# Another order of the work in a recurrent mixer: gate branch, conv tiles, scans and the split weights

### What is the reference?

```python
h = h + 0.5 * swiglu(rmsnorm(h, ffn_norm[0, 0]), ...)       # "FFN of the prefix"
hn = rmsnorm(h, mix_norm[0])
xb, yb = split(hn @ w_in, 2)                                # conv branch, gate branch
xc = conv_b + sum(xpad[:, k:k + S] * conv_w[k] for k in range(4))
r, i = sigmoid(xc @ gate_w + gate_b)                        # in 4 blocks of 256 channels
log_a = -8.0 * r * softplus(-a_param)
a = exp(log_a);  u = sqrt(1 - exp(2 * log_a)) * (i * xc)
hseq = scan(a, u)                                           # h[t] = a[t] * h[t-1] + u[t]
h = h + (hseq * gelu(yb)) @ w_out
...                                                         # FFN, shared K/V, FFN, attention, FFN, final norm
```

### What does the change do?

In the mixer the gate branch (`YB` blocks, their Gelu and their turning) moves from between conv tiles 1 and 2 to between the third and last gates (turned behind the last gates). The conv tiles 2 and 3 come right behind tile 1, and all eight conv weight blocks share two split slots instead of four. VectorE works conv tile 6 ahead of the second scans and tile 7 ahead of the third; the gained band (`band_g`) is made behind conv tile 7. Each scan's band columns are copied out (`y_f32`), and the products with the gate follow in three pieces behind the last gated inputs. For tiles 4 to 7 the squared decay is made on VectorE. In the first stage the constants of the recurrence are made at tile 6 instead of tile 0, and the sum of the squares over the partitions stands in the middle of weight block 3 instead of behind block 1.

```diff
@@ block numbers of the weight stream
-XB = [LRU0 + n for n in (0, 1, 10, 11, 13, 14, 16, 17)]
-YB = [LRU0 + 2 + n for n in range(DT)]
-GATE = [LRU0 + n for n in (12, 15, 18, 19)]
+XB = [LRU0 + n for n in (0, 1, 2, 3, 5, 6, 8, 9)]
+YB = [LRU0 + 11 + n for n in range(DT)]
+GATE = [LRU0 + n for n in (4, 7, 10, 19)]
+SQUARED_ON_DVE = (4, 5, 6, 7)
-for late, same in ((6, 4), (7, 5)):
-    W_SLOT[XB[late]] = W_SLOT[XB[same]]
+for t in range(2, DT):
+    W_SLOT[XB[t]] = W_SLOT[XB[t - 2]]
-        Y_PIECES = tuple(slice(t, t + 2) for t in range(0, DT, 2))
+        Y_PIECES = (slice(0, 4), slice(4, 6), slice(6, 8))
-        gate_tok = sq[:, :, :].rearrange("p a s -> p (a s)")
+        gate_tok = band_g[:, :, :].rearrange("p k t -> p (k t)")
@@ ScalarE
-                    if n == 0:
+                    if n == PARTS[0][1]:
                         act.wait_ge(lru_const, 2)
...
                 if t >= 4 and g == 0:
-                    act.wait_ge(y_product, (t - 4) // 2 + 1)
+                    act.wait_ge(lru_banded, t - 3)
...
                 for dst, fn, row in ((th[:, t % 2, :], ACT.Tanh, 10), (asq[t], ACT.Exp, 3), (r, ACT.Exp, 11)):
+                    if row == 3 and t in SQUARED_ON_DVE:
+                        continue
...
             first_tap(1)
-            act.wait_ge(rs_ready, 1)
-            act.wait_ge(w_used, YB[-1] + 1)
-            for half in range(2):
-                nc.scalar.activation(gate_tok[...], bank[half][:, :], ACT.Gelu_apprx_tanh, ...)
             first_tap(2)
+            round_weights(XB[2])
             first_tap(3)
+            round_weights(XB[3])
             gate(0, 0)
...
             gate(1, 3)
+            first_tap(6)
             roots_m2(1)
-            first_tap(6)
             first_tap(7)
...
             roots_m2(2)
+            act.wait_ge(rs_ready, 1)
+            act.wait_ge(w_used, YB[-1] + 1)
+            for half in range(2):
+                nc.scalar.activation(gate_tok[...], bank[half][:, :], ACT.Gelu_apprx_tanh, ...)
             gate(3, 0)
@@ VectorE
-                    if n == 0:
+                    if n == PARTS[0][1]:
                         lru_constants()
...
-            wait_left(dve, 2)
-            dve.wait_ge(band_copied, 1)
-            nc.vector.tensor_tensor(band_g[:, :, :], h_band[:, :, :], vec[...], ALU.mult).then_inc(band_gained, 1)
-            split_weights(DOWN1[-1] + DT - 2)
-            split_weights(DOWN1[-1] + DT - 1)
...
+            def gain_band():  
...
+                if t in SQUARED_ON_DVE:
+                    dve.wait_ge(lru_decay, DECAYS[t + 1])
+                    nc.vector.tensor_tensor(asq[t], lru_r[:, t % 4, :], lru_r[:, t % 4, :],
+                                            ALU.mult).then_inc(lru_squared, 1)
...
+                    dve.wait_ge(lru_scanned, t + 1)
+                    nc.vector.tensor_scalar(y_f32[:, t, :], lru_r[:, t % 4, columns(BAND)], 1.0, None,
+                                            ALU.mult).then_inc(lru_banded, 1)
...
             drain_conv_input(2)
+            split_weights(XB[2])
             conv(2)
             drain_conv_input(3)
+            split_weights(XB[3])
             conv(3)
-            recurrence_inputs(0)
             gated_inputs(0)
             scans(0)
-            product(0)
...
-            recurrence_inputs(1)
             gated_inputs(1)
-            scans(1)
-            product(1)
             drain_conv_input(6)
             conv(6)
+            scans(1)
             drain_conv_input(7)
             conv(7)
-            recurrence_inputs(2)
+            gain_band()
             gated_inputs(2)
             scans(2)
+            gated_inputs(3)
+            product(0)
+            product(1)
+            scans(3)
             product(2)
-            recurrence_inputs(3)
-            gated_inputs(3)
-            scans(3)
-            product(3)
@@ TensorE
+            def sum_between(k):
+                if k == DT // 2:
+                    sum_prefix_squares(0)
...
-                    ring_group(b, DT, hgv_hi, hgv_lo, lambda k: pe.wait_ge(hg_split, k + 1))
-                    if b == 1:
-                        sum_prefix_squares(0)
+                    ring_group(b, DT, hgv_hi, hgv_lo, sum_between if b == 3 else lambda k: pe.wait_ge(hg_split, k + 1))
...
-            conv_inputs(1)
-            pe.wait_ge(band_gained, 1)
-            for k in range(DT):
-                whole_block(YB[k], 1, k, DT, band_g, bank[0:2], HALF, None)
-            conv_inputs(2)
-            turn_gate(0)
-            turn_gate(1)
-            conv_inputs(3)
+            for t in range(1, 4):
+                conv_inputs(t)
...
             gates(2)
+            pe.wait_ge(band_gained, 1)
+            for k in range(DT):
+                whole_block(YB[k], 1, k, DT, band_g, bank[0:2], HALF, None)
             gates(3)
+            turn_gate(0)
+            turn_gate(1)
...
-            project(0, y_f32, lambda k: pe.wait_ge(y_product, k // 2 + 1))
+            project(0, y_f32, lambda k: pe.wait_ge(y_product, max(1, k // 2)))
```

More of the change, by code:

```diff
@@ L95 @@
 LRU_CONST_STEPS = 27
+SQUARED_ON_DVE = (4, 5, 6, 7)
+DECAYS = [sum(2 if n in SQUARED_ON_DVE else 3 for n in range(t)) for t in range(DT + 1)]
 SPLITS = [*range(LRU0), *XB]
 W_SLOT = {b: n % RING for n, b in enumerate(SPLITS)}
-for late, same in ((6, 4), (7, 5)):
-    W_SLOT[XB[late]] = W_SLOT[XB[same]]
+for t in range(2, DT):
+    W_SLOT[XB[t]] = W_SLOT[XB[t - 2]]
 SPLIT_BEHIND = {b: max((n for n in SPLITS if n < b and W_SLOT[n] == W_SLOT[b]), default=b - RING) for b in SPLITS}
@@ L107 @@
 RAW_PLACES = {"early": [(-1, N_BLOCKS)] * RAW_EARLY, "more": [(-1, N_BLOCKS)] * 3,
-              "first": [(-1, until) for until in (LRU0 + 2, XB[3] + 1, LRU0 + 2, XB[3] + 1, XB[3] + 1, XB[5] + 1,
+              "first": [(-1, until) for until in (LRU0 + 2, XB[3] + 1, XB[3] + 1, XB[3] + 1, XB[3] + 1, XB[5] + 1,
                                                   XB[3] + 1, XB[5] + 1, LRU0 + 2)],
@@ L332, in trunk_program @@
         lru_scanned = sem("lru_scanned")
+        lru_banded = sem("lru_banded")
+        lru_squared = sem("lru_squared")
         gelu_done = sem("gelu_done")
@@ L610, in _ @@
             first_tap(1)
-            act.wait_ge(rs_ready, 1)
-            act.wait_ge(w_used, YB[-1] + 1)
-            for half in range(2):
-                nc.scalar.activation(gate_tok[:, half * S:(half + 1) * S], bank[half][:, :], ACT.Gelu_apprx_tanh,
-                                     scale=rs[:, 0:1]).then_inc(gelu_done, 1)
             first_tap(2)
+            round_weights(XB[2])
             first_tap(3)
+            round_weights(XB[3])
             gate(0, 0)
@@ L642, in _ @@
             roots_m2(2)
+            act.wait_ge(rs_ready, 1)
+            act.wait_ge(w_used, YB[-1] + 1)
+            for half in range(2):
+                nc.scalar.activation(gate_tok[:, half * S:(half + 1) * S], bank[half][:, :], ACT.Gelu_apprx_tanh,
+                                     scale=rs[:, 0:1]).then_inc(gelu_done, 1)
             gate(3, 0)
@@ L892, in _ @@
             add_square(1, DT - 1)
-            wait_left(dve, 2)
-            dve.wait_ge(band_copied, 1)
-            nc.vector.tensor_tensor(band_g[:, :, :], h_band[:, :, :],
-                                    vec[:, V_MIX:V_MIX + DT].unsqueeze(2).broadcast_to([P, DT, BAND]),
-                                    ALU.mult).then_inc(band_gained, 1)
-            split_weights(DOWN1[-1] + DT - 2)
-            split_weights(DOWN1[-1] + DT - 1)
             dve.wait_ge(ms_summed, 1)
@@ L904, in _ @@
             invert(1)
+            def gain_band():
+                wait_left(dve, 2)
+                dve.wait_ge(band_copied, 1)
+                nc.vector.tensor_tensor(band_g[:, :, :], h_band[:, :, :],
+                                        vec[:, V_MIX:V_MIX + DT].unsqueeze(2).broadcast_to([P, DT, BAND]),
+                                        ALU.mult).then_inc(band_gained, 1)
             def drain_conv_input(t):
@@ L923, in conv, with recurrence_inputs @@
                         ALU.mult, ALU.add).then_inc(conv_step if k < CONV - 1 else conv_done, 1)
[L925 to L936, removed]
+            def recurrence_inputs(t):
+                if t >= 2:
+                    dve.wait_ge(lru_u, t - 1)
+                if t in SQUARED_ON_DVE:
+                    dve.wait_ge(lru_decay, DECAYS[t + 1])
+                    nc.vector.tensor_tensor(asq[t], lru_r[:, t % 4, :], lru_r[:, t % 4, :],
+                                            ALU.mult).then_inc(lru_squared, 1)
+                    dve.wait_ge(lru_squared, SQUARED_ON_DVE.index(t) + 1)
+                else:
+                    dve.wait_ge(lru_decay, DECAYS[t] + 2)
+                nc.vector.scalar_tensor_tensor(m2[t], asq[t], 1.0, th[:, t % 2, :], ALU.add,
+                                               ALU.mult).then_inc(lru_m2, 1)
+                dve.wait_ge(lru_decay, DECAYS[t + 1])
```

(17 more changed lines are left out.)

### Where does the old version spend its time?

How to read it: one execution, slowest core, us unless ns; L and a number is a source line. 1 busy time by engine, 2 the same in 40 slices (tenths; PEclk the granted TensorE clock), 3 DMA queues, 4 the chain that set the end, 5 groups by cost and what they waited for, 6 DMA issues and landing times.

```text
span 808.4 us, 7704 instructions; the slowest of 8 cores (802.9 to 808.4 us)
## 1 busy us (share of the span) xinstructions
PE 761.4 (94%) x3074; PEld 490.6 (61%) x3074; DVE 259.5 (32%) x377; ACT 216.5 (27%) x305; POOL 164.6 (20%) x80
## 2 busy tenths in 40 slices
PE   3899999999999999999999977999999999999975
PEld 2678788888888888878666633444644343643311
DVE  3773212433211443433925665000011212411102
ACT  4633222223221322234325692100100001320001
POOL 0155354444444444433000000000000000000000
PEclk9999999999999999999999988999999999999999
DMA  8973333322332321121882686888999999999994
GB/s 241 333 249 131 105 130 105 105 90 93 105 105 78 105 79 62 70 84 48 275 286 89 212 259 207 275 295 299 298 294 304 330 336 318 342 306 338 319 342 165
DMA packets 47603, 165.74 MB, mean 205 GB/s; under 512 B 6224, under 2 KB 6352, under 8 KB 47568
## 3 DMA queue, kind: packets, MB, share of 16 engines
q1 hardware_dynamic: 46320, 163.99, 61.6%
q10 hardware_dynamic: 1248, 1.25, 0.6%
HBM read 164.96 MB, written 0.26 MB: 204 GB/s over the span
## 4 chain that ended last, share of the span: by engine, by line
PE 87%; DMA 6%; DVE 2%; ACT 2%; issue 2%; SPq 1%; DVEq 0%
PE bank L1296 17%; PE bank L1224 16%; PE bank L1226 16%; PE bank L1225 16%; PE bank L1271 9%; PE bank L1283 5%; PE bank L1322 4%; DMA raw_act<-weights_dram 2%; DMA raw_ring<-weights_dram 2%; DMA raw_early<-weights_dram 2%; PE bank L1367 1%; PE bank L1368 1%; PE bank L1337 1%; SPq L448 1%; DVE sqsum L794 1%
## 5 line engine op out<-in xcount | busy, mean ns | idle before, releaser
L1224 PE MATMUL bank<-hg_hi,w_hi 128*128 128x512 f32 x416 | 165.2, 397 | 16.4 <-DVE w_lo L400 14.4
L1225 PE MATMUL bank<-hg_lo,w_hi 128*128 128x512 f32 x416 | 163.3, 393 | 0.0
L1226 PE MATMUL bank<-hg_hi,w_lo 128*128 128x512 f32 x416 | 163.1, 392 | 0.0
L1224 PEld LDWEIGHTS bank<-hg_hi,w_hi 128*128 128x128 f32 x416 | 78.9, 190 | 34.2 <-issue 16.1
L400 POOL TENSOR_TENSOR w_lo<-raw_early,w_hi 128x1024 fp32r<-128x1024 f32 x30 | 74.7, 2493 | 119.0 <-ACT w_hi L490 119.0
L1225 PEld LDWEIGHTS bank<-hg_lo,w_hi 128*128 128x128 f32 x416 | 78.8, 190 | 17.3 <-issue 1.0
L1226 PEld LDWEIGHTS bank<-hg_hi,w_lo 128*128 128x128 f32 x416 | 79.0, 190 | 16.6
L400 POOL TENSOR_TENSOR w_lo<-raw_first,w_hi 128x1024 fp32r<-128x1024 f32 (+1 forms) x27 | 62.8, 2326 | 77.6 <-ACT w_hi L490 77.6
L465 POOL TENSOR_TENSOR rs<-mean_sq,minus_half 128x1 f32<-128x1 f32 x6 | 3.3, 549 | 346.3 <-DVE mean_sq L1057 333.4
L1224 PE MATMUL bank<-act_hi,w_hi 128*128 128x512 f32 x176 | 68.7, 391 | 1.3 <-DVE act_lo L871 1.3
L810 DVE TENSOR_TENSOR tmp<-bank,rstd 128x512 f32<-128x512 f32 x44 | 30.1, 690 | 119.8 <-PE bank L1226 119.7
(11 more groups left out here) (227 smaller groups left out, 865.3 us busy)
## 6 DMA issues: line engine op xcount, KB each, us to landing
raw_early<-weights_dram SPq DMA_DIRECT2D x90, 512.0 KB, 6.1
raw_act<-weights_dram SPq DMA_DIRECT2D x48, 512.0 KB, 11.1
raw_ring<-weights_dram SPq DMA_DIRECT2D x41, 512.0 KB, 9.1
raw_hg<-weights_dram SPq DMA_DIRECT2D x40, 512.0 KB, 9.5
raw_more<-weights_dram SPq DMA_DIRECT2D x30, 512.0 KB, 9.5
raw_first<-weights_dram SPq DMA_DIRECT2D x25, 512.0 KB, 3.6
h<-weights_dram SPq DMA_DIRECT2D x24, 512.0 KB, 16.1
raw_first<-weights_dram SPq DMA_DIRECT2D x8, 384.0 KB, 16.8
```

The source lines that it names most:

```text
L1224: nc.tensor.matmul(dst, hi, x_hi[:, k, :], start=(k == 0), stop=False)
L1225: nc.tensor.matmul(dst, hi, x_lo[:, k, :], start=False, stop=False)
L1226: mm = nc.tensor.matmul(dst, lo, x_hi[:, k, :], start=False, stop=(k == k_tiles - 1))
```

### How long did it take before?

| what | value |
|---|---|
| time, median | 806.7 us |
| profiled execution: its own time, span of its slowest core (3) | 810.6 us, 808.4 us |
| TensorE busy | 761.4 us (94%) |
| VectorE, ScalarE, GpSimd busy | 259.5, 216.5, 164.6 us |
| granted TensorE clock 445-465, 465-485, 485-505, 505-520 us | 1.00, 0.83, 0.83, 1.00 |
| granted TensorE clock 48-52, 52-56, 56-60, 60-65 us | 1.00, 0.77, 0.80, 1.00 |
| TensorE's wait for the last product (`sq`, L961), once | 4.4 us |
| TensorE's wait for the sum of squares (`sqsum`, L794), once | 1.5 us |
| share of DMA time 425-445, 520-600, 680-740 us | 0.19, 0.90, 1.00 |

### What happened to the run time?

The kernel now needs 4.1% more time.

| | before | after |
|---|---|---|
| time of the profiled execution | 810.6 us | 839.14 us |
| its span, slowest core | 808.4 us (core 3) | 836.9 us (core 5) |
| mean granted TensorE clock of the cores | 0.987 to 0.991 | 0.949 to 0.952 |
| TensorE, VectorE, ScalarE, GpSimd busy | 761.4, 259.5, 216.5, 164.6 us | 788.8, 260.5, 213.6, 164.6 us |

The kernel became slower: 839.86 us median, ratio 1.0406 with a 95% interval from 1.0361 to 1.0451. The medians over all executions (819.35 and 839.86 us) do not give that ratio, because it compares fast executions only: two of the four of the kernel before took 832.0 and 853.02 us and are left out, and in later executions of it such times went with one to three pairs of cores at a mean granted clock near 0.955 or lower, the others at 0.99.

What follows compares the result with a forecast made beforehand. The prediction took TensorE to bound the time where the change acts, with the weight stream following it. From 806.7 us, the front's +4.5 and the mixer's -1 gave 810 us, range 802 to 816.

Steps and rivals of the forecast that it cites:

- The front: First stage: the later sum of squares delays Silu and weight block 4, TensorE idles 8 us; net +4.5 us, clock included.
- The order of VectorE: Mixer: VectorE makes the gained band at about 456 us, third gates end near 450; 6 us idle in place of 5.43.
- The mixer: Gate branch moved ahead of the last gates, another 4 us idle before the first product; sum -1 us, between -5 and +3.
- What the mixer gains or loses reaches the end: Behind the mixer: the weight stream follows TensorE, so the mixer's change, forecast at -1 us, reaches the end.
- The way to the other side: Mixer: band gained before the third gates end, TensorE never idles there, 12 us won, 799 us; no separate chance given.

### Why was the prediction wrong?

The prediction said 810 us (802 to 816), from a front that costs 4.5 us and a mixer that gains 1. The kernel took 839.86 us, 1.0406 times the time before. **Main cause:** TensorE now idles 5.5 us ahead of the gate branch, starts it out of that idle stretch, and some microseconds after its return to full clock the granted clock falls to 0.81 and stays there for about 160 us of dense work, on nearly every core (15 of 16 pairs of cores over four executions). Moving one line, so that VectorE makes the gained band before conv tile 6 and TensorE never waits for it, gave 805.7 us (ratio to before 0.9982); putting one wait back on TensorE in that kernel, 5.6 us of idle, gave 839.57 us. In the old order 6.83 us of idle ahead of the gate branch, where it used to stand, brought the fall on four of eight cores of one execution.

Point by point:

- **The front, +4.5 us: right.** The sum of the squares in the middle of weight block 3 was to delay root, reciprocal, first drain, Silu and weight block 4, and idle TensorE 8 us; the trace has 7.7 us idle and the mixer reached 4.0 us later (393.56 us against 389.59). With the front put back as before the changed kernel took 834.31 us, 5.5 less; with the band made early and no 0.81 on any core, putting it back gave 800.41 us against 805.11. So 4.0 to 5.5 us.
- **The order of VectorE (gained band ready near 456 us, 6 us idle ahead of the gate branch in place of 5.43 us ahead of the last gates): right in its times.** The idle stretch was 5.5 us and the band was made at 458.39 to 459.62 us, which is the forecast plus the delay of the front.
- **The mixer, -1 us: wrong, and this is the step that failed.** It counted an idle stretch as its own length and a short stretch at the lower clock level, set the new one equal to the old one, and put what the clock does some microseconds after the restart at nothing. In its place the runs showed that what follows a restart can cost near five times the stretch itself. In one execution of the changed kernel cores 4 and 5 had a mean clock of 0.985 and took 809.8 and 810.3 us, while the other six, at 0.946 to 0.951, took 834.4 to 837.9: the 0.81 is worth some 26 us, and without it the time would have been some 812 us (these spans and about 2 us more, as in the other executions), inside the range. Where it is absent the term was near its forecast. From the second sum of the squares to the matmuls on `sqs` in the FFN behind the mixer, the six cores without 0.81 of the changed kernel with its old front took 120.4 to 121.2 us, and the eight of the kernel before 119.6 to 121.2; in the changed kernel, all cores at 0.81, it was 125.9 to 127.9.
- **What the mixer gains or loses reaches the end, as the weight stream follows TensorE: nearly right here.** The weight stream paid back little: 162 us at 0.81 are 30 us at full clock lost, and some 26 reached the end. A fall early in the mixer cost less: in the old order, from 408 us on, cores took 826.6 to 828.2 us with it and 810.1 and 813.7 without.
- **The way to the other side** (band ready before the third gates end, no idle in the mixer, 12 us won, 799 us): with the band made early the kernel took 805.7 us. The gate branch no longer waits, but the wait for the first product, 4.3 us, and its low stretch remain, and so does the front. The mixer stretch named above takes 112.4 to 113.5 us then, so some 7 of the 12 us were won. With the front put back as before too, the two executions without a fall took 800.4 us, some 6 us less than the kernel before; the late band turned that gain into a loss.

The Trainium skill, page "TensorE: Matmul & The Clock Gate", part 1, section "Seeing it yourself", has a third state beside the two clock levels: a peak-current limiter that takes a whole die to 13/16 of the clock (0.8125, 1.95 GHz) once three cores of it run dense matmuls, and holds it while the load lasts. The level agrees with the 0.81 of these traces. Two things differ, and there the measurement decides: in the profiled execution all eight cores of the kernel before ran dense matmuls at 1.00 from 500 us on, and in the traces the fall came on pairs of cores (6 and 7 alone, with extra matmuls in place of the first idle stretch), not on a die. Held strictly, that rule would have put both kernels at 0.81 throughout and changed nothing between them. Two of 19 executions of the kernel before did come near it: at 906.74 and 914.24 us, the four cores of one die had mean clocks of 0.813 to 0.850; they left no trace.

What is shown and what is not: that the idle stretch ahead of the gate branch brings the 0.81 on is shown in the new order by taking it away and by putting it back with one wait; in the old order it brought the fall on four of eight cores. Counted by pairs of cores (0 and 1, 2 and 3, and so on) with a mean clock under 0.975 over all executions, the changed kernel has 15 of 16, with its old front 12 of 24, with the early band 2 of 40, with the early band and the old front 3 of 16, with the early band and the idle stretch put back 13 of 20, the old order with the added idle stretch 14 of 20, and the kernel before 18 of 76. So the restart makes the fall far likelier, not certain, and one pair is enough, since the slowest core sets the time. It is not the only way in: 11 of 19 executions of the kernel before had at least one such pair and took 829.5 us or more, so the 4% of the change are measured against the others, and much of the change is that a fall which comes in about half of the executions now comes in all.

An idle stretch is not the whole condition either. The kernel before idles 5.43 us ahead of its last gates, and on all eight cores of the profiled execution came back from it to 1.00 and stayed there until the next idle stretch; with idle added ahead of the gate branch, two cores fell behind that same stretch. Behind the 4.3 us wait for the first product two cores fell, and six did not, in the kernel in which 28 extra matmuls filled the first idle stretch; all six executions of it had one to three low pairs, against 2 of 40 pairs with the early band, where the same wait stands. The load of the DMA engines does not tell the cases apart: its share was 0.95 and 1.00 in the 8 us ahead of the fall in the gate branch (core 5 of the changed kernel) and 0.96 where the last gates of the kernel before started without one (core 3, 468 to 472 us), 0.13 at the start of the first product where it fell (core 6, 490 to 494 us) and 0.00 where it did not (core 0). Why a restart does it, by a step of current or otherwise, and what else it needs, was not tried. Nor was it settled whether the new front, with its own idle stretch, makes the fall likelier, as 15 of 16 pairs against 12 of 24 suggest.

### What carries over to other kernels?

Before an idle stretch of TensorE is moved, ask what starts behind it: on eight cores a restart into dense float32 matmuls can be followed by a long stretch at 0.81, and an equal exchange of idle time is then not an equal exchange. Where one cheap instruction of another engine (here 1.2 us of VectorE) releases a long matmul block, put it ahead of everything that the block does not need. And hold the clock row of the page after a change against that of before first: equal counts of matmuls with a longer busy time point to the clock (here 27.4 us of TensorE), and no wait in the chain names it. Count over several executions and by cores, too: a time that one pair of cores sets can come in every second execution of one kernel and in every one of another.

### What did the hardware show that was not expected?

- The stretch at 0.81 lasted nearly the same time wherever it began. By the clock records of the traces it ran 159 to 163 us on every core that showed it, the stretches at 0.50 inside it included: from 468 to about 630 us in the changed kernel, from 408 to about 571 us with the idle stretch in the old order, from about 499 to 660 us with 28 extra matmuls ahead of the gate branch. The two cores of a pair (0 and 1, 2 and 3, 4 and 5, 6 and 7) had it for the same time to about a nanosecond (161.73 us on cores 6 and 7 with the extra matmuls). So in these traces its end followed its start, whatever the kernel did by then. Mean clocks of 0.89 to 0.90 (the execution of the changed kernel at 869.16 us) and 0.81 to 0.85 (two of the kernel before) are too low for one such stretch; of those executions there is no trace.
- Within it TensorE could still fall to 0.50 in an idle stretch (0.59 at 492 to 496 us, core 5 of the changed kernel) and came back to 0.81, not to 1.00.
- 28 extra matmuls on constant operands, put where TensorE had idled ahead of the gate branch, kept the clock at 1.00 and, on all eight cores of the profiled execution, kept the gate branch free of the 0.81. Only the stretch they filled was saved: behind the next idle stretch, of 4.3 us, two cores fell.
